# dt multiplied into the decay blocks, and the convolution's centre tap made by ScalarE, in a bidirectional SSD stage

**Profiler page.** The page is one execution under the profiler, slowest core; times in us unless marked ns, Lnnn a source line. Parts: engine busy times, 40 slices in busy tenths (PEclk is TensorE's granted clock), DMA queues, the critical chain, the costliest instruction groups (busy, mean ns, idle before and its releaser), DMA issues. The chain is left out here.

```text
span 773.2 us, 10051 instructions; the slowest of 8 cores (770.1 to 773.2 us)
## 1 busy us (share of the span) xinstructions
PE 735.5 (95%) x3713; PEld 604.2 (78%) x3713; DVE 622.5 (81%) x807; ACT 419.0 (54%) x601; POOL 194.2 (25%) x271
## 2 busy tenths in 40 slices
PE   6999999999999999999999999998799999799997
PEld 6998878888887888878888666885677777578885
DVE  4657988779799787997878977787787878789886
ACT  5644265544425345253452565865576666477874
POOL 1000303308143181431814584300111120000000
PEclk9999999999999999999999999999999999999999
DMA  7825221322313212152132267649123318889990
GB/s 216 195 98 162 82 71 39 86 79 55 97 34 96 88 55 89 42 146 93 55 89 41 61 201 198 228 123 291 49 88 130 137 58 245 270 236 334 332 321 28
DMA packets 29584, 103.22 MB, mean 133 GB/s; under 512 B 4064, under 2 KB 4448, under 8 KB 29408
## 3 DMA queue, kind: packets, MB, share of 16 engines
q1 hardware_dynamic: 28368, 99.43, 41.1%
q0 software_dynamic: 1024, 3.15, 2.1%
q10 hardware_dynamic: 144, 0.00, 0.0%
HBM read 100.99 MB, written 1.57 MB: 133 GB/s over the span
## 5 line engine op out<-in xcount | busy, mean ns | idle before, releaser
L204 DVE TENSOR_TENSOR w_lo<-w_raw,w_hi 128x1024 fp32r<-128x1024 f32 (+1 forms) x116 | 147.3, 1302 | 57.4 <-ACT w_hi L199 56.9
L214 PE MATMUL proj<-hT,w_hi 128*128 128x512 f32 x384 | 156.8, 408 | 0.0
L215 PE MATMUL proj<-hT,w_hi 128*128 128x512 f32 x384 | 151.6, 395 | 0.0
L216 PE MATMUL proj<-hT,w_lo 128*128 128x512 f32 x384 | 151.1, 393 | 0.0
L199 ACT ACTIVATE w_hi<-w_raw 128x1024 fp32r<-128x1024 f32 (+1 forms) x116 | 117.6, 1046 | 59.0 <-PE proj L216 43.1
L786 DVE SCALAR_TENSOR_TENSOR conv_sum<-conv_in,vec,conv_sum 128x1024 f32<-128x1024 f32 x96 | 128.9, 1343 | 3.4
L214 PEld LDWEIGHTS proj<-hT,w_hi 128*128 128x128 f32 x384 | 72.2, 188 | 17.6 <-issue 1.7
L215 PEld LDWEIGHTS proj<-hT,w_hi 128*128 128x128 f32 x384 | 72.3, 188 | 17.2 <-issue 1.7
L216 PEld LDWEIGHTS proj<-hT,w_lo 128*128 128x128 f32 x384 | 72.2, 188 | 16.7
L574 POOL TENSOR_TENSOR conv_in<-conv_in,vec 128x14 f32<-128x14 f32 x48 | 12.1, 252 | 267.0 <-ACT conv_in L681 266.9
L735 ACT ACTIVATE conv_sum<-conv_sum 128x1024 f32<-128x1024 f32 x24 | 25.5, 1061 | 73.1 <-DVE conv_sum L786 72.9
(11 more groups left out here) (385 smaller groups left out, 1737.3 us busy)
## 6 DMA issues: line engine op xcount, KB each, us to landing
w_raw<-in_stream SPq DMA_DIRECT2D x120, 512.0 KB, 5.6
w_raw_ahead<-in_stream SPq DMA_DIRECT2D x49, 512.0 KB, 8.2
n_x<-in_x SPq DMA_DIRECT2D x8, 512.0 KB, 8.6
group_rows<-in_rows POOLq DMA_DIRECT2D x8, 256.0 KB, 4.4
w_raw<-in_stream SPq DMA_DIRECT2D x4, 352.0 KB, 9.7
scratch_y<-y_off POOLq DMA_DIRECT2D x8, 128.0 KB, 3.0
probs<-scratch_y SPq DMA_DIRECT2D x1, 1024.0 KB, 9.6
tail_post_row<-in_rows SPq DMA_DIRECT2D x2, 512.0 KB, 13.4
```

The source lines that it names most:

```text
L204: self.nc.vector.tensor_tensor(self.lo_of(n)[:, cs], self.raw_of(n)[:, cs], self.hi_of(n)[:, cs].bitcast(F32), ALU.subtract).then_inc(self ...
L214: pe.matmul(out, a[0], b[0], start=start, stop=False)
L215: pe.matmul(out, a[0], b[1], start=False, stop=False)
L216: return pe.matmul(out, a[1], b[0], start=False, stop=stop)
```

**Old kernel.**

- median of 3 runs: 774.24 us (772.93 to 774.5)
- the profiled execution: own time, span: 774.97 us, 773.2 us
- busy, share of the span: PE, DVE, ACT, POOL: 95%, 81%, 54%, 25%
- 150 to 425 us (sum of the stretches read): PE, DVE: 274.6 us of 275, 232.7 us of 275
- longest single waits of TensorE, 50 to 470 us: 1.2, 1.2, 0.4, 0.3 us, once each
- L781, first tap with bias, 128x1024, x24: 22.1 us, 920 ns each
- L786, one later tap, 128x1024, x96: 128.9 us, 1343 ns each
- L735, SiLU on ScalarE, 128x1024, x24: 25.5 us, 1061 ns each
- L956, a 128x132 operation of VectorE: 289 ns
- L977, decay blocks times the masked C·B, 128x1024: 1225 ns each

**Reference program.**

```python
xbc = jax.nn.silu(centred_depthwise_conv(xbc, conv_w[l], conv_b[l]))     # 5 taps, bias
...
xs = (x * dt[..., None]).reshape(b, c, L, g, hg, p)
la_cum = jnp.cumsum((dt * a_coef).reshape(b, c, L, g, hg), axis=2)
seg = la_cum[:, :, :, None] - la_cum[:, :, None, :]
decay_ls = jnp.exp(jnp.where(lower, seg, -jnp.inf))
cb = jnp.einsum('bclgn,bcsgn->bclsg', Cc, Bc)
y_diag = jnp.einsum('bclsgh,bcsghp->bclghp', cb[..., None] * decay_ls, xs)
...
y = y_f + y_b + d_skip * xh        # forward and backward scans summed
```

**Modification.** Three parts:

- VectorE multiplies dt into the decay blocks, one instruction for each of the 8 blocks (2 directions x 4 heads) with the masked C·B as second factor, and then adds the two directions' blocks. TensorE takes `x_tok` itself and does four products a group in place of eight. GpSimd's `x_diag` is gone.
- The centre tap of the 24 units of B and x, with the bias, is made by ScalarE (Identity with scale and bias) right behind its two copies into `conv_in`; VectorE adds the other four taps.
- Bookkeeping: a tile of its own for the chunk sums, two semaphores fewer.

```diff
+    (ScalarE, in slot(s), behind the two copies into conv_in, ahead of cT and token_layout)
+                    act.wait_ge(pad_in, 2 * u + 2)
+                    if u >= 2:
+                        act.wait_ge(turned_mm, u - 1)
+                        if u % 3 == 2:
+                            act.wait_ge(bT_done, u // 3 + 1)
+                    ch = unit_channels(u) * (TAPS + 1)
+                    nc.scalar.activation(acc[u % 2][:], pad[:, :, EDGE:EDGE + P], ACT.Identity, scale=vec[:, ch + EDGE:ch + EDGE + 1],
+                                         bias=vec[:, ch + TAPS:ch + TAPS + 1]).then_inc(centre_done, 1)
...
     (VectorE)
+            def conv_around(to, source, channels, done):
+                nonlocal conv_steps
+                ch = channels * (TAPS + 1)
+                for n, k in enumerate((0, 1, 3, 4)):
+                    if n:
+                        dve.wait_ge(conv_step, conv_steps)
+                    last = nc.vector.scalar_tensor_tensor(out=to, in0=source(k), scalar=vec[:, ch + k:ch + k + 1], in1=to,
+                                                          op0=ALU.mult, op1=ALU.add)
...
                 if unit(u):
+                    dve.wait_ge(centre_done, u + 1)
                     dve.wait_ge(pad_done, u + 1)
-                    if u >= 2:
-                        dve.wait_ge(turned_mm, u - 1)
-                        if u % 3 == 2:
-                            dve.wait_ge(bT_done, u // 3 + 1)
-                    conv(acc[u % 2][:], lambda k: pad[:, :, k:k + P], unit_channels(u), conv_done)
+                    conv_around(acc[u % 2][:], lambda k: pad[:, :, k:k + P], unit_channels(u), conv_done)
...
                     dve.wait_ge(seg_exp, g + 1)
-                    nc.vector.tensor_tensor(decay[:], decay[:], cb_masked[:].unsqueeze(2).to_broadcast([P, 2, HPG, P]),
-                                            ALU.mult).then_inc(m_done, 1)
+                    for d in range(2):
+                        for h in range(HPG):
+                            q = d * HEADS + g * HPG + h
+                            last = nc.vector.scalar_tensor_tensor(out=decay[:, d, h, :], in0=decay[:, d, h, :],
+                                                                  scalar=dt_tab[:, 0, q:q + 1], in1=cb_masked[:, d, :],
+                                                                  op0=ALU.mult, op1=ALU.mult)
+                    last.then_inc(m_part, 1)
+                    dve.wait_ge(m_part, g + 1)
+                    nc.vector.tensor_tensor(decay[:, 0], decay[:, 0], decay[:, 1], ALU.add).then_inc(m_done, 1)
...
     (GpSimd)
-                    for d in range(2):
-                        last = nc.gpsimd.tensor_tensor(heads(x_diag[:, d, :]), heads(x_tok[:, 0, :]),
-                                                       per_head(dt_tab[:, 0, group_heads(g, d)]), ALU.mult)
-                    last.then_inc(xd_done, 1)
...
     (TensorE)
-                    pe.wait_ge(xd_done, g + 1)
+                    pe.wait_ge(tok_done, 3 * g + 3)
...
                     for h in range(HPG):
                         hs = slice(h * HD, (h + 1) * HD)
-                        for d in range(2):
-                            last = pe.matmul(right[:, hs], decay[:, d, h, :], x_diag[:, d, hs], start=d == 0, stop=d == 1)
+                        last = pe.matmul(right[:, hs], decay[:, 0, h, :], x_tok[:, 0, hs], start=True, stop=True)
```

More of the change, by code:

```diff
@@ L457, in stage_ssd @@
         xs = [sb(f"x_weighted{s}", [P, 2, GW]) for s in range(4)]
-        x_diag = sb("x_diag", [P, 2, GW])
+        after_chunk = sb("la_after_chunk", [P, TT, 2 * HEADS])
         decay = sb("decay", [P, 2, HPG, P])
@@ L493, in quarter @@
             return gates[q // 2][:, q % 2 * HALF:(q % 2 + 1) * HALF]
-        after = x_diag[:].rearrange("p a b -> p (a b)").rearrange("p (t h) -> p t h", t=TT)
+        after = after_chunk[:]
         rows_in, group_in, gate_in = keep["small_in"], [sem(f"group_rows_in{s}") for s in range(2)], sem("gate_bias_in")
+        centre_done = sem("conv_centre_done")
         pad_in, pad_done, conv_done, feat_done = sem("pad_in"), sem("pad_done"), sem("conv_done"), sem("feat_done")
@@ L504, in stage_ssd @@
         cb_mm, cb_done, m_done = sem("cb_mm"), sem("cb_masked_done"), sem("decay_weighted")
-        xs_done, xs_used, xd_done, skip_done = sem("x_weighted_done"), sem("x_weighted_used"), sem("x_diag_done"), sem("y_skip_done")
+        xs_done, xs_used, skip_done, m_part = sem("x_weighted_done"), sem("x_weighted_used"), sem("y_skip_done"), sem("decay_part_weighted")
         states_added, state_copied, off_mm, diag_mm = sem("states_added"), sem("state_copied"), sem("off_mm"), sem("diag_mm")
         y_diag, off_done, y_done, y_sq, y_scale, y_out = sem("y_diag_added"), sem("y_off_scaled"), sem("y_gated"), sem("y_squared"), sem("y_scaled"), keep["y_out"]
-        sin_in, sin_done, lat_sq, lat_mean, lat_rooted = sem("sin_in"), sem("sin_done"), sem("lat_squared"), sem("lat_mean"), sem("lat_rooted")
+        angles_then_means, sin_done, lat_sq, lat_rooted = sem("angles_then_means"), sem("sin_done"), sem("lat_squared"), sem("lat_rooted")
         dve_step, conv_step, act_step, lat_done = sem("ssd_dve_steps"), sem("conv_steps"), sem("ssd_act_steps"), keep["lat_done"]
@@ L668, in token_layout @@
                         act.wait_ge(xs_done, g * (TT - 1))
-                        act.wait_ge(xd_done, g)
+                        act.wait_ge(diag_mm, g)
                         act.wait_ge(skip_done, g)
@@ L738, in slot @@
                 if s == 4:
-                    act.wait_ge(sin_in, 1)
+                    act.wait_ge(angles_then_means, 1)
                     nc.scalar.activation(sine[:], angle[:], ACT.Sin).then_inc(sin_done, 1)
@@ L751, in slot @@
                 if s == 7:
-                    act.wait_ge(lat_mean, 1)
+                    act.wait_ge(angles_then_means, 2)
                     nc.scalar.activation(lat_root[:], lat_stat[:], ACT.Sqrt).then_inc(lat_rooted, 1)
@@ L788, in conv @@
                     if k < TAPS - 1:
+                        last.then_inc(conv_step, 1)
+                        conv_steps += 1
+                last.then_inc(done, 1)
+            def conv_around(to, source, channels, done):
[6 more added lines that the diff above has]
+                                                          op0=ALU.mult, op1=ALU.add)
+                    if n < 3:
                         last.then_inc(conv_step, 1)
@@ L843, in angles @@
                 chained(nc.vector.tensor_scalar(angle[:], angle[:], PI_F32, -PI_F32, ALU.min, ALU.max))
-                nc.vector.tensor_scalar(turns[:], angle[:], 0.5, None, ALU.mult).then_inc(sin_in, 1)
+                nc.vector.tensor_scalar(turns[:], angle[:], 0.5, None, ALU.mult).then_inc(angles_then_means, 1)
             def rope_key():
@@ L1003, in slot @@
                     dve.wait_ge(lat_sq, 1)
-                    nc.vector.tensor_scalar(lat_stat[:], lat_stat[:], 1.0 / KVR, EPS, ALU.mult, ALU.add).then_inc(lat_mean, 1)
+                    nc.vector.tensor_scalar(lat_stat[:], lat_stat[:], 1.0 / KVR, EPS, ALU.mult, ALU.add).then_inc(angles_then_means, 1)
                     rope_key()
```

**Forecast.** TensorE was taken to bound the scan stage, 274.6 us busy of 275. Terms -7.6 + 6.7 + 1.8 + 2.2 - 0.8 gave +2.3 us, the likeliest a little under, +1.6 us: predicted 775.8 us, range 770.5 to 779.5 us.

**After the run.** New time over old: 1.0134, so slower.

| | before | changed |
|---|---|---|
| time, slowest core | 774.24 us, the median of 774.24, 772.93 and 774.5 us | 784.16, 784.71, 786.98 us |
| ratio | 1 | 1.0134, 95% interval 1.0104 to 1.0164 |
| profiled execution: own time, spans of the 8 cores | 774.97 us, 770.1 to 773.2 us | 786.98 us, 774.7 to 785.2 us |
| mean granted clock of the 8 cores | 0.992 to 0.995 | 0.985 to 0.996 |

The change makes the kernel about 10 us slower. Runs in which the cores of a die were granted a lower clock for long and took over 1.5% longer (802.01 us of the changed kernel, for one) are left out; runs with a shorter such stretch (785.0 to 787.3 us) remain in the intervals of the table of experiments, and widen them.

What follows compares the result with a forecast made beforehand.

Steps and rivals of the forecast that it cites:

- the delay of the segments: Scan stage, seven of eight groups: segments start about 0.25 us later, beyond losing the shorter batch's 0.95 us; +1.8 us.
- VectorE's chunk sums: Slots where TensorE's state products follow these sums: VectorE 0.6 us longer, TensorE waits 0.5 us in three to six groups; +2.2 us.
- the last diagonal batch: Last group of the scan stage: no segments follow this batch, so it alone keeps its gain of 0.95 us.
- a late wait for VectorE: Late in the scan stage: one TensorE wait of 1.2 us on VectorE should shrink by some 0.8 us.
- The chain through ScalarE: Before the segments: centre tap (1.06 us) delays emptying `turned` to near 289.7, segments to near 290.0; seven groups lose 0.95 us.
- the segments' slack of 1.1 us: One profiled slot before the change: emptying `turned` ends at 288.64, segments start at 289.76, 1.1 us late to it.

**Why the prediction missed, and what the runs showed.**

**The measured outcome and its main cause.** The kernel became slower by 1.34% (1.0104 to 1.0164), from 774.2 to about 784.7 us, where 775.8 us and a range of 770.5 to 779.5 us had been given. The scan stage, counted from its first projection matmul to the start of the last one of the gates, took 423.4 us before; after, it took 430.7 us on a core whose clock did not fall and up to 435.0 us on the others. TensorE, which bounds the stage, saves 0.9 us in each of eight diagonal batches, but its waits there grow from 3.1 to 15.2 us. 9.4 us of them come before the log-decay segments: ScalarE makes the centre tap ahead of emptying the PSUM tile that the segments need. With the tap moved behind that emptying and nothing else changed, this wait was 1.9 us and the stage fell from 430.7 to 424.7 us.

Neither half of the change does it alone. With only the centre tap on ScalarE the stage grew by 2.2 us, with only dt in the decay blocks by 4.1 us, with both by 7.3 us. In five groups dt alone made the slot with the segments 0.9 us shorter, and with the tap in front of the emptying the same slot was 0.4 us longer than before, whether the diagonal batch was short or long: the tap took the whole gain back. What the move leaves is VectorE's part, the chunk sums and the end of the stage.

**Where the sum went wrong.** Without the clock, +2.3 us was foreseen and +7.3 us measured, on a core that kept its clock. The sum had four terms: the delay of the segments, +1.8 us foreseen and +3.5 measured; VectorE's chunk sums, +2.2 and +2.9; the last diagonal batch, which was to keep its gain of 0.95 us and cost 1.6; and a late wait for VectorE, -0.8 and -0.7. It had no term for TensorE's clock.

**The chain through ScalarE was right, its size was not.** The prediction saw that the tap delays the emptying and that seven groups lose the shorter batch's 0.95 us and 0.25 us more. It took the tap for 1.06 us, the time of a SiLU. It takes 1.255 us, and the emptying came 1.3 us later. The second error was to read the segments' slack of 1.1 us in one group and to use it for all: in the first group they followed the emptying by 0.16 us. Measured in lengths of slots (one slot projects one unit of 128 channels), that is +0.4 us in five groups and in the last one with segments, and +1.3 us in the first. The Trainium skill ("ScalarE: Activation LUTs", What ACT_TABLE_LOAD costs) states 186 ns + 0.833 ns an element for immediate scale and bias, and about 93 ns more for each per-partition operand. That is 1039 and 1225 ns at 1024 elements, estimates by that page; the trace agrees with 1061 and 1255 ns.

**The chunk sums were right in place, a little short.** Foreseen were 1.5 to 3 us of waits, because VectorE's decay work in that slot grows by more than the tap it loses; measured was +2.9 us over four groups. The eight operations and the sum took 2.9 us (2.19 and 0.69), for the 2.65 us estimated. That VectorE is the limit in these slots was shown by giving it the tap back: the waits for the chunk sums went from 2.5 to 5.7 us, and this kernel, with dt alone changed, took 783.6 us beside 773.9 to 776.8 us for the kernel before.

**The step that failed outright: the last diagonal batch was to keep its gain.** This is the largest miss of the sum, 2.5 us. Just there VectorE's eight operations run beside GpSimd's multiplications and take 4.69 us, not 2.19, and TensorE waits 3.0 us for them. With GpSimd held back they took 2.19 us and the wait went, but GpSimd then finished late, and the stage stayed at 430.7 us; so the contention makes this wait, but its absence alone does not win the time back. From the last transposes to the end the stage is 1.6 us longer than before, 0.1 us with the tap alone and 1.4 us with dt alone. The Trainium skill ("GPSIMD Engine Reference", 1. Specifications) says that GpSimd's SBUF interfaces are shared with VectorE, with contention when a VectorE instruction has two SBUF inputs. These have two, and the trace agrees, with 4.69 against 2.19 us.

**Idle time was priced at its own length.** On top of the waits come falls to half speed that the sum had no term for. Before the change no core has one between 40 and 500 us. After it, six cores have one behind the idle 2.0 us near 145 us and five behind the idle 3.0 us near 466 us, at about 1.7 us each and more for one that lasted longer. That is 2.4 us in the mean of the cores and 4.3 us on the worst, and the metric is the slowest of eight. With filler matmuls in the waits no core's clock fell there and all had 430.7 or 430.8 us.

**What remains with both waits treated.** Emptying first and holding GpSimd back, both in one kernel, gave a ratio of 1.0033 (0.9980 to 1.0087) and 424.7 us on every core: not told from the kernel before in the whole time, and still 1.3 us longer in the stage, where VectorE's small operations cost 3.7 us in four groups. In the mean of the eight cores the changed kernel's span grew by 9.3 us and its stage by 9.7 us, 7.3 us of it waits and 2.4 us the clock. How this divides on the slowest core of a given run stays approximate, since falls move from core to core between runs.

**What to carry to other kernels.**

- When an engine off the critical path gets a new piece of work, its place in that engine's order can matter more than its size: put it behind the step for which the bounding engine waits. Here the move alone took 6.0 us off a stage that had grown by 7.3 us; giving the tap back to VectorE took 3.2 us off.
- A shorter batch on the bounding engine is worth nothing if what follows it waits for another engine that had about as much slack as the batch got shorter. Read for each such batch when the next one's other inputs are ready.
- A new idle time on TensorE costs its own length and a possible fall of the clock, worth 1.7 us or more here. Behind 2.0 us of idling it came on six of eight cores, and with the slowest core as metric one that escapes does not help.

**What the runs showed of the hardware that was not expected.**

- A 128x1024 Identity on ScalarE with per-partition scale and bias took 1255 ns (24 of them, 1249 to 1264), a SiLU of that size without them 1062 ns.
- 128x128 operations of VectorE with two SBUF inputs and a per-partition scalar took 346 ns at the median, 2.19 us for eight in a row; beside GpSimd's multiplications one took up to 707 ns, eight 4.69 us, one for each multiplication. GpSimd hardly paid in this overlap (0.66 us for a 128x256 multiplication, 0.61 us alone), but beside VectorE's 128x1024 subtractions of weight tiles or convolution taps one took about 1.59 us for as long as the overlap lasted, and eight took 8.10 us.
- In the changed kernel no fall of the clock came between 40 and 500 us behind an idle time of TensorE of 1.3 us or less. Behind 2.0 us it came on six of eight cores, behind 3.0 us on five. With the centre tap alone on ScalarE it came on one core of eight behind 1.10 us, so a short wait was no protection; it lasted 3.4 us mostly, and 6.8 us on some cores.
